# The last down product of a two-layer diffusion backbone, computed in two halves of its columns

## The diff under test

The down product of `s.1` runs over the left 256 columns for all eight blocks of output features, then over the right 256. Each half has its own square sums, statistic, norm, residual update and stores (16 stores of 256 columns in place of 8 of 512). Every weight tile is read twice, so all eight have to be in place at once: two further tiles, `wdy`, lie where the prompt's output block was, and are loaded once VectorE has finished with it. The store of the prompt's result waits for the second block of the down product instead of step 19 of the up product. The core of the diff:

```diff
+        wdy = ring("wdy", [sb("wdy%d" % i, O_A + 5632 * i, (NFC, 128)) for i in range(2)])
...
+        HALF = {"l": slice(0, 256), "r": slice(256, 512)}
+        for half in HALF:
+            msb_t["s", half] = msb_t["s", 0][:, :, HALF[half]]
...
         def down_ring(stg_, dc):
-            return (wdx, "wdx") if stg_ == "s.1" and 2 <= dc < 6 else (wd, "wd")
+            if stg_ != "s.1" or dc < 2:
+                return wd, "wd"
+            return (wdx, "wdx") if dc < 6 else (wdy, "wdy")
...
 # TensorE
+            def last_down():
+                prior = None
+                for blk in ("l", "r"):
+                    for dc in range(8):
+                        nd = ("dw", "s.1", dc)
+                        r, pre = down_ring("s.1", dc)
+                        wt = r.take(nd) if blk == "l" else r.tile(nd)
+                        n = ("m", "s.1", dc, blk)
+                        b = open_in(psum, n)
+                        pe.wait_ge(*landed(r, pre, nd))
+                        for fc in range(NFC):
+                            if dc == 0 and blk == "l" and (fc == 0 or fc > 17):
+                                pe.wait_ge(*PROD.of(("s.1", max(fc, 17), 0)))
+                            m = pe.matmul(b[:, 0:256], lhsT=wt[:, fc], rhs=act_t["s.1"][:, fc, HALF[blk]],
+                                          start=fc == 0, stop=fc == NFC - 1)
+                        m.then_inc(*MM.up(n))
+                        if prior:
+                            post_stat("s.1", *prior)
+                        prior = (dc, blk)
+                post_stat("s.1", *prior)
...
-            ffn_down("s.1", lambda: None)
-            for _ in norm("s.e"):
-                pass
+            last_down()
...
 # ScalarE
-            ffn_down("s.1", lambda: None)
-            for _ in norm("s.e"):
-                pass
+            for dc in range(8):
+                evac_m("s.1", dc, "l")
+            for dc in range(8):
+                evac_m("s.1", dc, "r")
+                if dc == 1:
+                    rstd_of(("s.1", "post", "l"))
+            rstd_of(("s.1", "post", "r"))
...
 # VectorE
+            def last_tail(blk, c):
+                x = ("s.1", "post", blk)
+                gtg = gate_vec("s.1")
+                if c == 0:
+                    dve.wait_ge(*RSTD.of(x))
+                    dve.wait_ge(*MSB.of(("s.1", 7, blk)))
+                n = x + (c,)
+                t = tn.take(n)[:, 0:256]
+                ev = tn.before(n)
+                if ev:
+                    dve.wait_ge(*ev)
+                dve.tensor_tensor(out=t, in0=msb_t["s", blk][:, c], in1=rst.tile(x)[:, 0:256], op=ALU.mult).then_inc(*TN.up(n))
+                if c == 7:
+                    rst.ended(x, TN, n)
+                dve.wait_ge(*TN.of(n))
+                dve.scalar_tensor_tensor(out=X("s", c, blk), in0=t, scalar=gtg[:, c:c + 1], in1=X("s", c, blk),
+                                         op0=ALU.mult, op1=ALU.add).then_inc(*XUP.up(("s.1", blk, c)))
+                tn.ended(n, XUP, ("s.1", blk, c))
...
-            ffn_down("s.1", lambda: None)
-            for _ in norm("s.e"):
-                pass
+            for dc in range(8):
+                add_square("s.1", dc, "l")
+            for dc in range(8):
+                add_square("s.1", dc, "r")
+                if 2 <= dc < 6:
+                    last_tail("l", 2 * dc - 4)
+                    last_tail("l", 2 * dc - 3)
+            for c in range(8):
+                last_tail("r", c)
...
 # GpSimd
             for dc in range(4, 8):
+                if dc == 6:
+                    pool.wait_ge(*XUP.of(("p.1", 0, 7)))
                 load_down("s.1", dc)
...
 # SyncE
-            sp.wait_ge(*MM.of(("u", "s.1", 19, 0)))
+            sp.wait_ge(*MM.of(("m", "s.1", 1, "l")))
             for c in range(8):
                 for blk in range(2):
                     sp.wait_ge(*XUP.of(("p.1", blk, c)))
                 sp.dma_start(out=yT_out["p"][:, c * 1024:(c + 1) * 1024], in_=Xp[:, c]).then_inc(*OUT.up(("p", c), 16))
-            for c in range(8):
-                sp.wait_ge(*XUP.of(("s.1", 0, c)))
-                sp.dma_start(out=yT_out["s"][:, c * 512:(c + 1) * 512], in_=Xso[:, c]).then_inc(*OUT.up(("s", c), 16))
-            sp.wait_ge(*OUT.of(("s", 7)))
+            for blk in ("l", "r"):
+                for c in range(8):
+                    sp.wait_ge(*XUP.of(("s.1", blk, c)))
+                    o = c * 512 + HALF[blk].start
+                    sp.dma_start(out=yT_out["s"][:, o:o + 256], in_=X("s", c, blk)).then_inc(*OUT.up(("s", blk, c), 16))
+            sp.wait_ge(*OUT.of(("s", "r", 7)))
```

More of the change, by code:

```diff
@@ L127, in emit @@
         for name in list(SIGS) + ["w8_%d" % i for i in range(4)] + ["wd_%d" % i for i in range(2)] + ["wx_%d" % i for i in range(4)] + \
-                ["wdx_%d" % i for i in range(4)] + \
+                ["wdx_%d" % i for i in range(4)] + ["wdy_%d" % i for i in range(2)] + \
                 ["stage_%d" % i for i in range(16)] + ["l_xp%d" % i for i in range(8)] + ["l_d%d" % i for i in range(4)] + ["bm_%d" % i for i in range(4)] + \
@@ L245, in outs_of, with results_of @@
             return (0,) if stg_ in ("s.a", "s.1") else (0, 1)
+        def results_of(stg_):
+            return ("l", "r") if stg_ == "s.1" else outs_of(stg_)
         def before(stage_):
@@ L250, in X @@
         def X(g, c, blk):
+            if blk in HALF:
+                return Xso[:, c, HALF[blk]]
             if g == "p":
@@ L255, in width @@
         def width(g, blk):
-            return WID[g][blk]
+            return 256 if blk in HALF else WID[g][blk]
         def cols(g, blk):
-            return slice(OFF[blk], OFF[blk] + WID[g][blk])
+            return HALF[blk] if blk in HALF else slice(OFF[blk], OFF[blk] + WID[g][blk])
         def dvv(l, cd, kind):
@@ L282, in post_ring, with sums @@
         def post_ring(blk):
-            return ot if blk else st
+            return ot if blk in (1, "r") else st
+        def sums(blk):
+            return acc[1 if blk in (1, "r") else 0]
         def summed(stg_):
@@ L1001, in evac_m @@
                 if oc == 0 and summed(stg_):
-                    t = acc[blk][:, 0:w]
+                    t = sums(blk)[:, 0:w]
                     free_sum(stg_, blk)
@@ L1444, in add_square @@
                     dve.wait_ge(*ACC.of(x + (c - 1,)))
-                dve.tensor_tensor(out=q if c == last else acc[blk][:, 0:w], in0=acc[blk][:, 0:w], in1=q,
+                dve.tensor_tensor(out=q if c == last else sums(blk)[:, 0:w], in0=sums(blk)[:, 0:w], in1=q,
                                   op=ALU.add).then_inc(*ACC.up(x + (c,)))
```

## The computation

```python
def _rmsnorm(x, g):
    xf = x.astype(jnp.float32)
    y = xf * lax.rsqrt(jnp.mean(xf * xf, axis=-1, keepdims=True) + EPS)
    return (y * g.astype(jnp.float32)).astype(x.dtype)

def _swiglu(h, w_gate, w_up, w_down):
    return (jax.nn.silu(h @ w_gate) * (h @ w_up)) @ w_down

# second half of each layer; xp: prompt tokens, xs: sample tokens
xp = xp + gt_mp * _rmsnorm(mp, g[1])
xs = xs + gt_ms * _rmsnorm(ms, g[1])
fp = _rmsnorm(xp, g[2]) * (1.0 + sc_fp) + sh_fp
fs = _rmsnorm(xs, g[2]) * (1.0 + sc_fs) + sh_fs
xp = xp + gt_fp * _rmsnorm(_swiglu(fp, ffn_w_gate[i], ffn_w_up[i], ffn_w_down[i]), g[3])
xs = xs + gt_fs * _rmsnorm(_swiglu(fs, ffn_w_gate[i], ffn_w_up[i], ffn_w_down[i]), g[3])
```

## Baseline

| what | value |
|---|---|
| time before, median of 3 runs | 1339.4 us (1335.07 to 1339.66) |
| the profiled execution's own time | 1338.8 us |
| span of its slowest core (core 1) | 1337.2 us |
| spans of the 8 cores | 1323.4 to 1337.2 us |
| TensorE busy / VectorE / ScalarE, share of the span | 92% / 44% / 43% |
| share of TensorE in the chain that ended last | 77% |
| granted TensorE clock, mean of the slowest core | 0.976 |

### One profiled run, no edit

The page is one execution under the profiler, slowest core; times in us unless marked ns, Lnnn a source line. Parts: engine busy times, 40 slices in busy tenths (PEclk is TensorE's granted clock), DMA queues, the critical chain, the costliest instruction groups (busy, mean ns, idle before and its releaser), DMA issues.

```text
span 1337.2 us, 22060 instructions; the slowest of 8 cores (1323.4 to 1337.2 us)
## 1 busy us (share of the span) xinstructions
PE 1225.4 (92%) x7335; PEld 601.4 (45%) x7335; DVE 583.6 (44%) x1029; ACT 581.0 (43%) x1070; POOL 146.2 (11%) x265
## 2 busy tenths in 40 slices
PE   2478999999999999999978999999999999999994
PEld 1143435444444445555544554553344444434442
DVE  0478773731211184211274343754666633327213
ACT  2396566631112275112467655764545314333121
POOL 1100600011100101100000000112111000101100
PEclk9799989999999999999989999999999999999998
DMA  9985873458866736865644653656746244947991
GB/s 201 205 175 147 143 173 66 76 98 139 146 110 115 123 63 116 139 106 89 117 104 107 133 119 65 108 84 102 135 74 115 50 72 88 143 92 115 167 236 66
DMA packets 48973, 157.86 MB, mean 118 GB/s; under 512 B 5953, under 2 KB 12129, under 8 KB 48610
## 3 DMA queue, kind: packets, MB, share of 16 engines
q0 software_dynamic: 34752, 124.17, 55.9%
q1 hardware_dynamic: 14114, 32.28, 7.3%
HBM read 265.91 MB, written 14.68 MB: 210 GB/s over the span
## 4 chain that ended last, share of the span: by engine, by line
PE 77%; DMA 7%; DVE 6%; issue 5%; ACT 4%; SPq 0%; DVEq 0%; POOL 0%; ACTq 0%; POOLq 0%
PE ps L464 35%; PE ps L503 17%; PE ps L528 6%; PE ps L646 5%; DVE tn L1357 3%; DMA w<-adaW 2%; PE ps L663 2%; DMA Xp<-xT_p 2%; DMA wd<-dW 1%; PE ps L599 1%; PE ps L703 1%; PE ps L617 1%; PE ps L752 1%; PE ps L680 1%; PE ps L405 1%
## 5 line engine op out<-in xcount | busy, mean ns | idle before, releaser
L464 PE MATMUL ps<-hT_p,w 128*128 128x512 bf16 x1408 | 319.6, 380 | 1.2 <-DMA w<-guW 1.2
L464 PEld LDWEIGHTS ps<-hT_p,w 128*128 128x128 bf16 x1408 | 131.9, 98 | 162.9 <-issue 14.6
L464 PE MATMUL ps<-hT_s,w 128*128 128x512 bf16 (+1 forms) x880 | 168.1, 347 | 3.2 <-ACT hT_s L962 2.9
L503 PE MATMUL ps<-act_p,wd 128*128 128x512 bf16 x704 | 154.4, 379 | 1.0 <-DMA wd<-dW 1.0
L1037 ACT ACTIVATE sg<-ps 128x512 f32<-128x512 f32 (+1 forms) x110 | 61.4, 558 | 214.2 <-PE ps L464 211.3
L1012 ACT ACTIVATE sq<-ps 128x512 bf16<-128x512 f32 x100 | 57.1, 571 | 200.3 <-PE ps L503 167.5
L1445 DVE TENSOR_TENSOR acc<-acc,sq 128x512 f32<-128x512 f32 x71 | 46.2, 653 | 208.5 <-ACT sq L1012 208.0
L464 PEld LDWEIGHTS ps<-hT_s,w 128*128 128x128 bf16 x880 | 86.2, 99 | 78.5 <-issue 9.7
L503 PEld LDWEIGHTS ps<-act_p,wd 128*128 128x128 bf16 x704 | 68.3, 98 | 83.8 <-issue 2.5
L1229 ACT ACTIVATE pT_s<-ps 128x512 bf16<-128x512 f32 x112 | 63.3, 596 | 55.3 <-DVE ps L1684 34.4
L1419 DVE TENSOR_TENSOR act_s<-sg,ps 128x512 bf16<-128x512 f32 (+1 forms) x66 | 40.1, 608 | 107.4 <-PE ps L464 106.6
(11 more groups left out here) (164 smaller groups left out, 1659.2 us busy)
## 6 DMA issues: line engine op xcount, KB each, us to landing
w<-guW POOLq DMA_DIRECT2D x77, 512.0 KB, 6.7
w<-adaW POOLq DMA_DIRECT2D x48, 512.0 KB, 8.8
wd<-dW POOLq DMA_DIRECT2D x28, 704.0 KB, 8.3
stage<-xtok_s SPq DMA_DIRECT2D x16, 512.0 KB, 19.7
w<-qkW POOLq DMA_DIRECT2D x16, 512.0 KB, 5.7
bm<-BM POOLq DMA_DIRECT2D x16, 384.0 KB, 8.1
wx<-guW POOLq DMA_DIRECT2D x11, 512.0 KB, 14.4
Xp<-xT_p SPq DMA_DIRECT2D x8, 512.0 KB, 23.8
```

The costliest lines, as they stand in the source:

```text
L464: m = pe.matmul(b[:, 0:w], lhsT=wt[:, half, dc], rhs=hT_t[g, blk][:, dc], start=dc == 0, stop=dc == 7)
L503: m = pe.matmul(b[:, 0:w], lhsT=wt[:, fc], rhs=act_t[stg_][:, fc, cols(g, blk)], start=fc == 0, stop=fc == NFC - 1)
```

## Timing with the edit

The kernel needs nearly the same time, 0.33% less.

The changed kernel takes 1335.25 us (median), the kernel before, timed again beside it, 1339.67 us; the ratio is 0.9967, with a 95% interval of 0.9954 to 0.9980. That is 4.4 us faster, a third of a per cent. (The medians are of all 20 executions of each kernel; the ratios here leave out those that ran disturbed, with a lower granted clock.)

The account below looks back on a forecast made before the run. The stretch was taken as bound by TensorE first and VectorE last. Pairs 4.4 us plus links 0.7 us minus statistic 0.3 us gave 4.8 us saved; the forecast was 1335.0 us, range 1331.0 to 1339.5 us.

Parts of the forecast that it names:

- Eight VectorE pairs behind the product: Tail operations left behind the last down product, now 256 columns wide: 7.4 us instead of 11.8, 4.4 us saved.
- The links between product and tail: Square, statistic and reciprocal root after the last down product, 2.9 us before: guessed 0.7 us less on half the columns.
- The product stays at about 38 us: Last down product on TensorE: 256-column matmuls at 0.108 us each, about 38 us, some 0.3 us more for left half's statistic.
- The strongest way to the other side: Last down product: narrow matmuls with new weights cost 0.121 us each, product takes 42.7 us, time stays at 1339.3 us.
- The two further weight tiles and the later store: Extra weight tiles and later store of the prompt's result: remove waits that didn't end last, so nothing saved.

## Looking back

### Why the prediction was right

The prediction was 1335.0 us, in a range of 1331.0 to 1339.5 us, with a chance of 0.72 that the time moves by less than 0.5%; 1335.25 us were measured, 0.33% faster. **Main cause: the last norm and residual update had no product to run under; now its left half runs under the right half's product, and the serial part behind the product shrank from 11.8 to 7.5 us.** With the left half's pairs (and the stores that follow them) put behind those of the right half, and nothing else changed, the kernel took 0.26% more than before the change (interval 0.11 to 0.41%), and the path from the start of the product to the end took 58.5 us in place of 51.0.

Term by term:

- *Eight VectorE pairs behind the product, 11.8 to 7.4 us, from 512- and 288-column rows carried on to 256 columns.* Right: 7.49 us. The operations were foreseen at 0.42 and 0.49 us and measured 0.419 and 0.484 us. The price isn't halved with the width: 0.686 us for the first operation at 512 columns and 0.419 us at 256 give, by a straight line through both, an estimate of 0.15 us at no columns, a part that doesn't shrink. That, with the gaps, is why the pairs went from 11.76 to 7.49 us and not to 5.88.
- *The links between product and tail (square, statistic, reciprocal root), 0.7 us less, a guess.* 0.74 us (2.94 to 2.20 us).
- *The product stays at about 38 us, plus 0.3 us for a statistic.* 38.66 us. The statistic took 0.22 us; the 352 matmuls took 0.1092 us each (16.82 us for 154) where half of 0.216 us is 0.108 us, so some 0.4 us were missing from the sum. The Trainium skill's page "TensorE: Matmul & The Clock Gate" (section "Back-to-back issue gap") gives 518 cycles for 512 columns and 262 for 256 as the gap between isolated matmuls, that is 215.8 and 109.2 ns at 2.4 GHz; the trace agrees, with 38.00 us / 176 = 215.9 ns before and 109.2 ns after. For a stream of weight loads and matmuls the same section of the Trainium skill gives about 131 ns at 512 columns; the product before, such a stream with a new weight for every matmul, shows 215.9 ns instead.
- *The strongest way to the other side: narrow matmuls with a new weight each at 0.121 us, and the gain is gone.* That price came from a stage in which many of the matmuls run in groups of eight, and the busy time of each group includes the pipeline's end (a 256-column matmul is 0.273 us from start to end, but the next starts 0.109 us after it; a group of eight takes 1.04 us). A longer run of the same matmuls in the trace of before already shows the lower price: 16 of them took 1.91 us, which is 0.273 us for the last and 0.109 us for each of the 15 others. In the long run of the product 0.121 us doesn't occur. The granted clock was 1.00 (the level of 2.4 GHz) over the whole product, before and after.
- *The two further weight tiles and the later store are worth nothing.* Half right. Alone, without the halves, they moved the time by 0.04% (interval -0.09 to +0.18%). But with the halves the later store matters: all eight weight tiles are then needed within the first 19 us of the product instead of 38. In the changed kernel, with the later store, TensorE waited for none of them, as forecast. With the store back at its old place, beside the weight loads, the last tile landed 40 to 43 us after its issue on the eight cores (36.5 to 39.4 us with the later store), and five of them stood still for 0.2 to 1.3 us. The prediction had looked at waits that would be taken away, and not at the nearer deadline that the halves set. The effect on the whole time is too small for that comparison (ratio to before 0.9972, interval 0.9935 to 1.0010), so only the waits in the trace show it.

The mechanism and the terms were right; the closeness of the total is partly luck. The errors of the sum do not cancel, they add up: the pairs were 0.1 us too good and the product 0.4 us too cheap, the links right by a guess, so the sum came to 4.8 us where the traces show 4.3 us and the medians 4.4 us. Taken off the 1339.4 us before, 4.8 us would have been 1334.6 us; the prediction says 1335.0 us and gives no reason for the 0.4 us between them, which are about what its sum had too much. And the 95% interval of the ratio is 3.5 us wide, so a hit to 0.25 us says nothing about the terms; they are borne out by the trace.

### What to carry to other kernels

Where the last stage of a kernel has no neighbour to hide its tail under, as here, splitting its product by columns makes one, as long as the half-width matmuls still stream at the rate of the wide ones (here 0.109 us each, where half of a wide one is 0.108 us). What is left exposed is one half's tail, which costs more than half (7.5 us of 11.8) because of the part per instruction that doesn't shrink. Before splitting, ask what the split makes due earlier: here every weight tile had to be in place after half the time, and with 4 MB of stores left beside the loads five of eight cores waited 0.2 to 1.3 us for the last one.

### What was not expected of the hardware

The product of 256-column matmuls, each with its own weight load, was expected to run without a gap; how little room it had was not. The loads were on record for 17.2 us of the 19.5 us of half of the product, 98 ns each, and the matmuls followed each other at 0.1092 us, 1% more per column than with 512 columns. Halving the last stores from 256 to 128 KB shortened issue to landing only from 2.0 to 1.7 us (medians), and the end behind the last operation stayed at 2.6 to 2.7 us.
